# A two-layer hybrid decoder step: all layers in one block, and the last quarter of the down product with tokens on the partitions

## What was changed

There is one block around all layers in place of two blocks for each layer and one behind them. TensorE waits for the semaphores yB and yA ahead of the output projection. The last quarter of the down product has a token tile stationary and 256 weight columns moving, so its result has tokens on the partitions; the 32 sample tokens go to four groups of 32 columns of the array and are summed by a product with a fold matrix. Its ScalarE copies and the turn behind it are gone. Tile 3 goes to bank 4. Norms are taken in the order of tiles 0, 4, 1, 2, 3; only tiles 2 and 3 are left for the head of the next layer or the end.

```diff
+        def place(ln, T):
+            return (0, 2, 3, 4, 1)[T] if ln and ln % 3 == 0 else T
+
+        def last_residual(v, key, T):
+            n = TILES[T][1]
+            x = xk[:n, T, 3 * W256:4 * W256]
+            ps = bk.take(v, key)
+            ins = v.scalar_tensor_tensor(x, x, ALPHA, ps[:n, 0:W256], ALU.mult, ALU.add)
+            bk.give(ins, key)
+            bk.given(v, key)
+            v.wait_ge(sig["v"], sig.up(v.bn_stats(stats4[:n, T, 3, :], x), "v"))
...
+        with nc.Block() as block:
             for l in range(DEPTH):
...
             def wout_tensor(pe):
+                pe.wait_ge(sig["yB"], sig.at("yB", 1))
+                pe.wait_ge(sig["yA"], sig.at("yA", 1))
...
-            with nc.Block() as block:
...
+                LAST_TILES = (2, 3, 4) if l == 0 else (4, 2, 3)
...
-                        turn_x_tensor(pe, bk, sig, LN0, i + 1, i + 1, (2, 3))
+                            T = LAST_TILES[i - 1]
+                            turn_x_tensor(pe, bk, sig, LN0, T, place(LN0, T), (2, 3))
...
-            DOWN_BANK = {(0, 0): 5, (1, 0): 6, (0, 1): 7, (1, 1): 0}
+                LAST_BANK = (5, 6, 7, 4)
+                down_part = cols(tmp, 2048 + 4 * KH * HT, W256)
...
-                for half in range(2):
-                    for i, r in (((0, 0), (0, 1), (1, 0), (1, 1)), ((0, 1), (1, 1), (0, 0), (1, 0)))[half]:
...
-                            ins = pe.matmul(ps, w[r][:, k, i * P:(i + 1) * P], hT[:, 2 * KC * r + k, c],
-                                            start=(r == half and k == 0), stop=(r != half and k == 2 * KC - 1))
...
+                    def token_tile(T, r):
...
+                        for k in range(2 * KC):
+                            ins = pe.matmul(ps, hT[:, 2 * KC * r + k, t0:t0 + P], w[r][:, k, :], start=(first and k == 0),
+                                            stop=(not first and k == 2 * KC - 1))
...
+                    def token_sample(r):
...
+                        for k in range(2 * KC):
+                            g = (k % 4) * NS
+                            ins = pe.matmul(ps[g:g + NS, :], hT[:, 2 * KC * r + k, SEQ:NT], w[r][:, k, :], start=(r == 0 and k < 4),
+                                            stop=(r == 1 and k >= 2 * KC - 4), skip_group_check=True)
...
+                    token_tile(0, 0)
+                    token_sample(0)
                     for pair in range(3):
                         turn_down(SQ - 1, pair)
-                        if half == 1 and (i, r) == (1, 1):
-                            turn_down(SQ, 0)
+                    token_tile(0, 1)
+                    token_sample(1)
+                    token_tile(1, 1)
+                    bk.given(pe, ("down", "part"))
+                    ps = bk.begin(pe, ("dt", q, 4), 4)
+                    bk.filled(pe.matmul(ps[:NS, 0:W256], const("fold"), down_part, start=True, stop=True), ("dt", q, 4))
+                    token_tile(1, 0)
+                    token_tile(2, 1)
                     if l < DEPTH - 1:
-                    for T in range(2):
-                        turn_x_tensor(pe, bk, sig, LN3, T, T, (2, 3))
-                for pair in (1, 2):
-                    turn_down(3, pair)
+                        turn_x_tensor(pe, bk, sig, LN3, 0, place(LN3, 0), (2, 3))
+                    sig.up(token_tile(3, 1), "downread")
+                    token_tile(2, 0)
+                    if l < DEPTH - 1:
+                        turn_x_tensor(pe, bk, sig, LN3, 1, place(LN3, 1), (2, 3))
+                    token_tile(3, 0)
...
-                down_half(3, 0, 0)
-                down_half(3, 1, 0)
-                down_half(3, 0, 1)
-                ln_scalar(s, sig, LN3, 0, 0)
-                ln_scalar(s, sig, LN3, 1, 1)
-                down_half(3, 1, 1)
+                    ps = bk.take(s, ("down", "part"))
+                    bk.give(s.activation(down_part, ps[:, 0:W256], ACT.Copy), ("down", "part"))
+                    for T in (0, 4, 1):
+                        ln_scalar(s, sig, LN3, T, place(LN3, T))
...
-        with nc.Block() as block:
             @block.vector
             def _(v):
-                for T in range(2, 5):
-                    down_residual(v, ("last", "dt", 3, T // 2), 3, T)
-                    ln_vector(v, sig, LN0, T, T)
+                for T in (2, 3):
+                    last_residual(v, ("last", "dt", 3, T), T)
+                    ln_vector(v, sig, LN0, T, place(LN0, T))
```

More of the change, by code:

```diff
@@ new lines, in build @@
+                pT = cols(tmp, 9216, H, 2, P)
+                Ps = cols(tmp, 8448, NMEM)
+                pTs = cols(tmp, 8704, 2, P)
+                mx = cols(tmp, 10240, 4)
+                sums = cols(tmp, 10244, 4)
+                inv = cols(tmp, 10248, 4)
+                qOwn = cols(xT, 0, NB, KC, NS)
+                pOwn = cols(big, 16 * NT, NB, 2, P)
+                V_SLOTS = [Vr[:, 0], Vr[:, 1], Vp, Kr[:, 0], Kr[:, 1]]
+                up_first = cols(big, 16 * NT + 4096, KC, W512)
@@ new lines, in build, with project_scalar @@
+                KEY_BANKS = (0, 1, 3)
+                pvs = cols(tmp, 10260, W256)
+                PROJ_ORDER = (0, 4, 1, 2, 3)
+                def project_scalar(s, pre, ln):
+                    for half in range(2):
+                        ps = bk.take(s, (pre, "part", half))
+                        bk.give(s.activation(partial[:, half, :], ps, ACT.Copy), (pre, "part", half))
+                    ln_scalar(s, sig, ln, 0, 0)
+                    ln_scalar(s, sig, ln, 4, 1)
+                    ln_scalar(s, sig, ln, 1, 2)
+                    turn_x_scalar(s, bk, sig, ln, 0)
+                    turn_x_scalar(s, bk, sig, ln, 4)
+                    ln_scalar(s, sig, ln, 2, 3)
+                    turn_x_scalar(s, bk, sig, ln, 1)
+                    turn_x_scalar(s, bk, sig, ln, 2)
+                    ln_scalar(s, sig, ln, 3, 4)
@@ L2258, in turn_down @@
-                    bk.filled(ins, ("dt", q, pair))
-                for g in range(2):
-                    bk.given(pe, ("xT", LN2, 2, g))
-                def up_product(u, i, left, right):
-                    ps = bk.begin(pe, ("up", u, i), (7 * u + i) % 8)
-                    for k in range(KH):
-                        ins = pe.matmul(ps[:, :HT], left[:, k, :], right[:, k, :], start=(k == 0), stop=(k == KH - 1))
-                    bk.filled(ins, ("up", u, i))
-                    return ins
@@ L2307, in down_product @@
-                def down_product(q, g, i):
-                    w, h = down_block(q, g)
-                    a, b = slice(0, P), slice(P, 2 * P)
-                    s_, x = wsum[:, g % 2], dsum[g % 2]
-                    left, right = ((w[:, :KH, a], h[:, :KH, t1]), (w[:, KH:, a], h[:, KH:, t1]), (s_[:, 1], x[:, 1]), (s_[:, 0], x[:, 0]),
-                                   (s_[:, 2], x[:, 2]), (s_[:, 3], h[:, KH:, t2]), (w[:, KH:, b], x[:, 3]))[i]
-                    if g == 0:
-                        bk.begin(pe, ("dn", q, i), (7 * (16 + q) + i) % 8)
-                    ps = psum[:, bk.turn[("dn", q, i)][0], :HT]
-                    for k in range(KH):
-                        ins = pe.matmul(ps, left[:, k, :], right[:, k, :], start=(g == 0 and k == 0), stop=(g == 3 and k == KH - 1))
-                    if g == 3:
-                        bk.filled(ins, ("dn", q, i))
-                    return ins
@@ L2356, in mlp_tensor @@
-                q, w = SQ, [None, None]
-                for half in range(2):
-                    for i, r in (((0, 0), (0, 1), (1, 0), (1, 1)), ((0, 1), (1, 1), (0, 0), (1, 0)))[half]:
+                        ps = bk.begin(pe, ("dt", q, pair), bank).rearrange("p (a c) -> p a c", a=2)
+                        for T in range(2 * pair, min(2 * pair + 2, 5)):
+                            t0, n = TILES[T]
+                            for i in range(2):
+                                ins = pe.transpose(ps[:n, T % 2, i * P:(i + 1) * P], yT[:, i, t0:t0 + n], ident)
@@ new lines, in turn_down, with up_product @@
+                        bk.filled(ins, ("dt", q, pair))
+                    for g in range(2):
+                        bk.given(pe, ("xT", LN2, 2, g))
+                    def up_product(u, i, left, right):
+                        ps = bk.begin(pe, ("up", u, i), (7 * u + i) % 8)
+                        for k in range(KH):
+                            ins = pe.matmul(ps[:, :HT], left[:, k, :], right[:, k, :], start=(k == 0), stop=(k == KH - 1))
+                        bk.filled(ins, ("up", u, i))
+                        return ins
@@ new lines, in mlp_tensor @@
+                    first_half(2)
+                    for T in (4, 3):
+                        for g in range(2):
+                            bk.given(pe, ("xT", LN2, T, g))
+                    for u in range(PAIRS):
+                        w = slab_pe(pe, 17 + u // 2)
+                        a, b = up_blocks(u)
+                        s_ = wsum[:, u % 2]
+                        if u > 2:
```

(222 more changed lines are left out.)

1086 lines of the change are left out of this document (449 added, 637 removed).

## The program it belongs to

```python
mix = jnp.concatenate([y_m, y_r, y_g, y_w], axis=-1) @ P['w_out']
x = _layer_norm(ALPHA * x + mix, P['ln1_g'], P['ln1_b'])
x = _layer_norm(ALPHA * x + _cross_attn(x, mem_k, mem_v, P['xa_wq'], P['xa_wo']), P['ln2_g'], P['ln2_b'])
ff = jnp.square(jax.nn.relu(x @ P['w_up'])) @ P['w_down']      # 1024 -> 4096 -> 1024
x = _layer_norm(ALPHA * x + ff, P['ln3_g'], P['ln3_b'])
```

## Where the time went without the edit

| what | value |
|---|---|
| time, median of 3 (lowest to highest) | 2288.65 us (2288.25 to 2293.71) |
| the profiled execution, its time | 2292.29 us |
| the profiled execution, its span | 2290.5 us |
| TensorE products (PE) | 2235.9 us busy, 98% |
| weight loads (PEld) | 1637.0 us, 71% |
| VectorE (DVE) | 1096.4 us, 48% |
| ScalarE (ACT) | 432.3 us, 19% |
| mean granted TensorE clock | 0.991 |
| DMA | 217.27 MB, mean 95 GB/s |

### One profiled run, no edit

The page is one execution under the profiler, slowest core; times in us unless marked ns, Lnnn a source line. Parts: engine busy times, 40 slices in busy tenths (PEclk is TensorE's granted clock), DMA queues, the critical chain, the costliest instruction groups (busy, mean ns, idle before and its releaser), DMA issues. The chain is left out here.

```text
span 2290.5 us, 32150 instructions
## 1 busy us (share of the span) xinstructions
PE 2235.9 (98%) x13494; PEld 1637.0 (71%) x13494; DVE 1096.4 (48%) x1951; ACT 432.3 (19%) x915; POOL 117.5 (5%) x208
## 2 busy tenths in 40 slices
PE   7999999999999999999999999999999999999997
PEld 5877765546865888888878777565488468888885
DVE  5652235545434544675166422555454264447643
ACT  2332122021211212000023321222113022220000
POOL 0111101000000000000002111010001000000000
PEclk9999999999999999999999999999999999999999
DMA  7121113243434122222242111143246322222221
GB/s 267 65 74 40 46 47 83 93 138 147 184 130 146 38 74 103 81 74 74 74 131 74 38 39 58 43 115 113 86 174 221 111 92 74 74 83 101 74 74 39
DMA packets 136335, 217.27 MB, mean 95 GB/s; under 512 B 33672, under 2 KB 67776, under 8 KB 136064
## 3 DMA queue, kind: packets, MB, share of 16 engines
q1 hardware_dynamic: 133888, 211.02, 26.9%
q10 hardware_dynamic: 2304, 4.20, 0.5%
HBM read 198.39 MB, written 14.58 MB: 93 GB/s over the span
## 5 line engine op out<-in xcount | busy, mean ns | idle before, releaser
L726 PE MATMUL psum<-xT,ring 128*128 128x256 f32 (+1 forms) x768 | 223.6, 417 | 0.1
L2266 PE MATMUL psum<-tmp 128*128 128x272 f32 x768 | 181.4, 393 | 0.0
L2266 PEld LDWEIGHTS psum<-tmp 128*128 128x128 f32 x768 | 145.8, 190 | 30.8 <-issue 0.8
L726 PEld LDWEIGHTS psum<-xT,ring 128*128 128x128 f32 x768 | 132.2, 190 | 35.6 <-issue 10.2
L677 PE MATMUL psum<-xT,ring 128*128 128x256 f32 (+1 forms) x512 | 122.3, 398 | 4.4 <-ACT big L1813 2.0
L723 PE MATMUL psum<-ring,ext 128*128 128x512 f32 x256 | 121.3, 606 | 4.5 <-ACT ext L1793 4.5
L2367 PE MATMUL psum<-big,ring 128*128 128x256 f32 (+1 forms) x512 | 118.3, 393 | 0.0
L677 PEld LDWEIGHTS psum<-xT,ring 128*128 128x128 f32 x512 | 97.7, 193 | 26.4 <-issue 4.6
L2685 PE MATMUL psum<-ring,big 128*128 128x512 f32 x256 | 113.1, 595 | 0.0
L826 PE MATMUL psum<-ring,big 128*128 128x512 f32 x256 | 111.9, 594 | 0.0
L2367 PEld LDWEIGHTS psum<-big,ring 128*128 128x128 f32 x512 | 97.0, 190 | 19.7
(11 more groups left out here) (494 smaller groups left out, 3581.4 us busy)
## 6 DMA issues: line engine op xcount, KB each, us to landing
ring<-in_w_down SPq DMA_DIRECT2D x16, 2048.0 KB, 7.6
ring<-in_w_in SPq DMA_DIRECT2D x14, 2048.0 KB, 8.4
ring<-in_w_up SPq DMA_DIRECT2D x14, 2048.0 KB, 7.7
big<-in_cache_mem_k SPq DMA_DIRECT2D x16, 1024.0 KB, 6.8
ring<-in_xa_wk SPq DMA_DIRECT2D x4, 2048.0 KB, 8.7
ring<-in_xa_wv SPq DMA_DIRECT2D x4, 2048.0 KB, 10.7
ring<-in_w_out SPq DMA_DIRECT2D x4, 2048.0 KB, 9.0
ring<-in_xa_wq SPq DMA_DIRECT2D x4, 2048.0 KB, 7.9
```

What stands on the lines that cost most here:

```text
L726: ins = pe.matmul(bank[:, :c.stop - c.start], wring[:, n % 2, k, i * P:(i + 1) * P], xTv[:, k, c], start=(k == 0), stop=(k == KC - 1))
L2266: ins = pe.matmul(ps[:, :HT], left[:, k, :], right[:, k, :], start=(k == 0), stop=(k == KH - 1))
```

## A guess before measuring

The prediction took the product engine, busy 98% of the span, as the bound, counting its standstill and the work behind its last product. Savings of 4.0 + 0.5 + 8 = 12.5 us gave 2276.3 us, range 2271 to 2283.

## Timing with the edit

New time over old: 0.9976, so close to no change.

| what | before | after |
|---|---|---|
| time, median of 20 executions (lowest to highest) | 2288.62 us (2284.41 to 2295.91) | 2285.72 us (2274.88 to 2289.37) |
| ratio to before, 95% interval | | 0.9976 (0.9964 to 0.9987) |
| the profiled execution, its time and span | 2292.29 us, 2290.5 us | 2284.82 us, 2282.9 us |
| mean granted TensorE clock of the profiled execution | 0.991 | 0.989 |
| TensorE products | 2235.9 us busy | 2240.6 us busy |

The kernel became a little faster: 2.9 us by the medians, 5.5 us by the ratio (0.0024 of 2288.6). It was forecast to become 12.3 us faster.

What follows compares the result with a forecast made beforehand.

Steps and rivals of the forecast that it cites:

- The meetings of all engines in the middle of the layers: Middle of each layer: TensorE no longer waits 2.1 us for the last engine; 2.0 us saved in each of two layers.
- Between the layers: The meeting between the layers costs TensorE 0.73 us; less the last tile's longer copy, 0.5 us is saved.
- The last quarter of the down product: First product to VectorE's first use of its last tiles: 61.1 us instead of 62.2, about 1 us gained.
- the changes of shape: In the last quarter of the down product, an estimated 0.8 us of its 61.1 us.
- The rival: Sample records not abreast at 256 columns: 13.8 us instead of 3.5 per layer, ending near 2297 us; slower had chance 0.05.
- The tail: Behind the last product: one tile's norm, 3.75 us, not three, 11.25; last quarter to end 67.7 us against 75.9, about 8 saved.
- The sum of these terms: Whole kernel: 4.0 us mid-layer meetings, 0.5 between layers and 8 from last quarter to end, 12.5 us saved.

## Afterwards

### Why the prediction was wrong

The prediction was 2276.3 us, 2271 to 2283; the kernel took 2285.72 us. The main cause is TensorE's granted clock: the change took 12.5 us out of the parts that it touches, and in the profiled pair 5.0 us of that came back as products at 1.2 GHz in parts that it does not touch. With spare full-size products, whose results nobody reads and which hold the clock up in both kernels (0.997 and 0.999), the same change is worth 10.4 us (2342.72 against 2332.30 us); without them the medians show 2.9 us.

The profiled execution of the kernel before, 2292.29 us, lies 3.7 us above that kernel's median, so the profiled pair shows less of the loss than the medians do. An estimate from all executions takes as lost the span times what the clock lacks to 1: the 20 of the kernel after have a mean span of 2282.5 us at a mean clock of 0.9904, 21.9 us lost; 23 of the kernel before have 2287.7 us at 0.9915, 19.4 us lost. Behind the last product, where the clock costs nothing, the profiled executions lost 2.3 and 5.3 us of these. So while it had work TensorE lost 19.6 us after and 14.1 us before, and the two mean spans, 5.2 us apart, would at equal clock be about 11 us apart.

Point by point:

- The meetings of all engines in the middle of the layers, 2.0 us each: held. The traces show 2.2 us each, and no wait of TensorE is left there.
- Between the layers, 0.5 us: held. The last quarter and the meeting gave 1.1 us, the larger copy of tile 3 at the head of the next layer took 0.7 us back, which leaves 0.4 us.
- The last quarter of the down product, 61.1 us from its first product to VectorE's last tile: held, 61.4 us (2214.70 to 2276.07). For the changes of shape in it the prediction put 0.8 us, for which no row of the kernel before stands; the kernel after shows about 0.5 us (32 full records take 7.00, 7.01 and 7.10 us up to a product of another shape, in place of 6.90, and the fold 0.55 us in place of 0.43). The rival, that the sample records of 32 columns would not run abreast, did not come about: 32 of them start within 1.87 us, 0.058 us each, against 0.216 us for a full record of the same 256 columns. The Trainium skill, TensorEngine Tiling (Array Packing), section Key Properties, says that tiles of the array work independently and that a change of the tiling drains the engine; the trace fits both, the first with the 0.058 us, the second with 0.33 us of the weight load's idle time on the way into the sample records and 0.41 us on the way out.
- The tail, from first product to the end 67.7 us: held, 68.2 us (2214.70 to 2282.9); against the kernel before that is 7.7 us, not 8. One thing in it was not seen: it needs both parts of the change. With the new quarter alone, the blocks put back, VectorE stood 24.10 us until the meeting and then took two tiles; that kernel took 2289.49 us, like the one before.
- The sum of these terms, 12.5 us, met the measured 12.5 us to the tenth by luck: 4.4, 0.4 and 7.7 us stand for 4.0, 0.5 and 8. (From 2288.65 us it gives 2276.15 us; the prediction has 2276.3.)
- The step that failed is the last one, from "the sum is 4.0 + 0.5 + 8 = 12.5 us" to 2276.3 us, and the sentence that it rests on, that what counts is time in which TensorE stands still and the work behind its last product. That leaves out how fast TensorE runs while it is busy. It took for granted that the more than 2,000 us which the change leaves alone would take what they took. They did not: in the profiled pair the thin stretches, those of the head groups whose products use few rows or columns of the array, took 10.0 us more in the second layer and 4.8 us less in the first.

What makes the difference there is, as far as the runs show, the place in time. The thin stretches hold the same products in both layers and in both kernels, with TensorE busy all but 0.45 us of a stretch at most, and which of them falls to 1.2 GHz changes from layer to layer and from kernel to kernel. The granted clocks of three such stretches of the second layer (1436 to 1460, 1488 to 1512 and 1578 to 1602 us) were 1.00, 0.86 and 1.00 in the kernel before and 0.86, 0.79 and 0.79 in the changed one. The merged block brings the second layer 2.6 us nearer to the first. With 2.6 us of products of no use put between the layers, and the block left merged, they had 1.00, 0.86 and 1.00 again, with 1.3 us 1.00, 0.86 and 0.79. With the 2.6 us the mean clock rose from 0.990 to 0.993, and the median fell to 2279.44 us; that it lies inside the range of the prediction is no merit of the prediction, which knew nothing of this. With one block alone, the quarter left as it was, the second layer had 0.86, 0.79 and 0.79 too, and the gain was lost whole: 2289.10 us, at a mean clock of 0.9895 where the kernel before had 0.9915.

The Trainium skill, TensorE: Matmul & The Clock Gate, section What's actually happening, says that the clock is granted by how busy the array has been lately, and that the monitor runs on its own and does not start anew with the kernel. The trace agrees with the first in so far as products of few rows or columns or a wait of TensorE went ahead of the falls, but a TensorE that the profile counts as busy fell too (23.55 of 24.00 us busy, granted 0.79). The second fits the spread of one kernel over its executions, 2274.88 to 2289.37 us at clocks from 0.995 down to 0.989.

What stays open: 15 of the 20 executions of the changed kernel had a mean clock of 0.990 or less, the other five 0.992 to 0.995. That the clock took the gain is shown by the two kernels with the clock held up. That the place in time decides which stretch falls is the reading that fits the two moved kernels; it rests on one profiled execution of each, and no run has an idle pause in place of the spare products. How a new execution comes to its place, and so whether the share would be the same elsewhere, is not known. The interval of the kernel with 2.6 us added (0.9941 to 0.9973) overlaps a little with that of the changed kernel (0.9964 to 0.9987), and the two ran on different occasions, each beside the kernel before; the row-for-row clocks carry the reading more than the two medians do.

### What to carry to other kernels

Where one engine is busy 98% of the span, a sum of removed waits is a forecast at equal clock only; before adding it up, read the granted clock by stretches, list the stretches of thin products that fall or nearly fall, and widen the range by what one layer's falls cost (here 10 us). To measure such a change, hold the clock up with spare full-size products in both kernels: the executions here then lay within 3.3 us of each other and showed the work itself. A mean clock over the span also counts the time behind the last product, where a low clock costs nothing (5.3 us in the kernel before, 2.3 us in the one after). And a tile that is finished earlier saves nothing as long as its reader waits for a meeting of all engines: here 24.10 us of VectorE.

### What the runs showed of the hardware that was not expected

- A busy TensorE falls to half clock: in the stretch from 1578 to 1602 us of the changed kernel it is busy 23.55 of 24.00 us and is granted 0.79 on average. What went ahead were products with 32 rows and 64 columns.
- 2.6 us of added products made a kernel of 2,286 us shorter by 6.3 us in the median, on another occasion; measured against the kernel before each time (ratios 0.9957 and 0.9976) it is some 4 us, and the two intervals overlap a little.
- The fall costs nearly the full factor of two for the thin products too: 1.02 us became 1.92 us for four records of 32 rows.
- A meeting of all engines can cost more than its wait: in the kernel before with spare products the clock fell at the one in the middle of the second layer (0.95 from 1630 to 1660 us), and in the kernel with the new quarter alone too (0.91 from 1605 to 1625 us); each fall cost about 1.7 us.
- The granted clock reads 1.00 at the start, where 32 records of the same shape took 9.12 us in one execution and 7.15 us in another: there the products' own times have to be read.
